# A two-block transformer on one core: down parts of the expert tiles loaded from ScalarE's queue, and the work behind the last expert in another order

## The chip, the cores and the metric

The kernel runs on one core of a Trainium2 chip. The metric is device time in microseconds (us) of one execution. The core has TensorE (matmuls), VectorE, ScalarE, GpSimd and SyncE; each runs its own list of instructions in order, and semaphores order them against each other. DMAs are issued by SyncE, ScalarE or GpSimd.

## The reference, cut to what matters

A block with two layers (a pooling and attention mixer, then a dense FFN in layer 0 and a mixture of experts in layer 1) is followed by a second block. The place of the change is the end of the first and the start of the second:

```python
def moe_swiglu(h, w_router, wg, wu, wd):            # 256 tokens, 8 experts, top 2
    gate = sum(one_hot(top_i, 8) * softmax(top_v))
    for e in range(8):                              # width 3584 = 28 chunks of 128
        y = y + gate[:, e:e+1] * swiglu(xt, wg[e], wu[e], wd[e])
...
x = x + moe_swiglu(rmsnorm(x, norm_ffn[1]), ...)
x = rmsnorm(x, final_norm)                          # end of block 1
# block 2, layer 0
h = modulate(rmsnorm_2(x, norm_g[0, 0]), sh1, sc1)
x = x + 0.5 * g1 * swiglu_2(h, ffn_w1[0, 0], ffn_w3[0, 0], ffn_w2[0, 0])
```

All values are float32. x is [256 tokens, 1024], held transposed in xT as 8 blocks of 128 x 256.

## The kernel before, in words

**Weights.** All weights stream from HBM as tiles of 128 x 3072 (1.5 MB) through `ring`, which has NS = 4 slots. For an FFN or an expert, a tile is one chunk of 128 hidden columns: its up part (2048 columns, 1 MB) and its down part (1024 columns, 0.5 MB), loaded by two DMAs. SyncE issues all of them in one loop over the tiles, alternately: an up part two tiles ahead after `up_free` (in the MoE: semaphore `up_used`), then the down part of tile i after `tile_used` has reached i - NS + 1. From expert 1 to 6 the tile's address is read from `order` (experts sorted by their token count), one `value_load` per expert.

**Products.** Each float32 operand is split in two parts: ScalarE writes the high part (`up_hi`, `down_hi`, L1161 and L1167), VectorE the rest (`up_lo`, `down_lo`, L1774 and L1781), and TensorE sums the products of parts. `down_lo` raises `tile_used`, `up_lo` raises `up_used`.

**One chunk of an expert.** TensorE: up of the next chunk (24 matmuls), a transpose, down of the chunk before. ScalarE: Silu (L1210), `rows_hi` (L1202), up_hi two chunks ahead, down_hi. VectorE: multiply (L1878), `rows_lo`, down_lo, up_lo two chunks ahead. Experts 2, 4 and 6 (`FEW_AT`) have at most 64 tokens and take four down products per chunk, the others six. In some chunks ScalarE also issues pieces of rows (64 KB): the results of the expert before to `slot_out` (L1239), and the token rows of the next one from `slot_rows` (L1247).

**Behind the experts.** Expert 7's result lies in PSUM banks 2 and 3, one per half of the 1024 columns. ScalarE copies half 0 to `ye` (after its table load, L1262 and L1265), VectorE half 1 (L1922); then TensorE multiplies ye with `scatter` (`scatter_last`, L2697) and VectorE adds the four banks to xT (L1927). The contributions of the other experts were added before. `head(5, half)` splits the first up part of the next FFN; it stands at chunk FX - 2 of expert 7 on both engines.

**Norm 5.** The final norm of block 1 and the first norm of block 2 are made in one step (`both`). ScalarE squares the 8 blocks of xT (L774), TensorE sums them over the partitions with a matmul by ones (L2131), ScalarE makes Ln and Exp (L759, L760) and raises `norm_root`. Then for each block k VectorE scales (L1344), ScalarE makes the high part (L807), VectorE the rest (L1352, `as_ready`). TensorE's `up(0)` of the FFN waits for as_ready block by block. In the other norms GpSimd first adds the squares of blocks 0 to 5 in pairs (L620), so that TensorE sums five blocks.

**Final squares.** The final norm's own sum is still needed for the residual: in norm 5 ScalarE also writes the squares of xT to hT (L810), GpSimd adds them in pairs (L721, `final_pairs`), and TensorE's `final_sum` (L2141), between up(0) and up(1), sums these; ScalarE waits for it in chunk 0. GpSimd issues the load of a row of c (L612, used by ScalarE at L1145) and of the first four `astream` blocks (L629) ahead of that.

## Time and profile before

| what | value |
|---|---|
| time, median of 3 runs | 2441.34 us (2438.36 to 2441.53) |
| profiled execution: time, span | 2436.53 us, 2434.8 us |
| mean granted TensorE clock | 0.999 of full speed |
| TensorE busy | 2410.2 us, 99% of the span |
| VectorE busy | 2043.3 us, 84% |
| ScalarE busy | 1512.0 us, 62% |
| GpSimd busy | 177.6 us, 7% |
| moved by DMA | 693.51 MB, mean 285 GB/s |

The experts run from about 405 to 1333 us. Busy shares are means over stages with different limits, so the rows further below are taken from single stretches. In a timeline row the first number is the start, the second the duration (from the first to the last of merged instructions), and the bracket is the idle time of the engine before it with what ended it. A letter q behind an engine's name is its sequencer.

### The profile page before, as it was taken

The numbers are of one execution on the slowest core, as the hardware profiler recorded it, in microseconds if no ns is written. First come the engines' busy times: TensorE is split into PE (matmuls) and PEld (weight loads), VectorE is DVE, ScalarE is ACT, GpSimd is POOL, SyncE is SP. The second block draws the span as 40 slices with busy tenths as digits, with TensorE's granted clock in tenths as the row PEclk, the third lists the DMA queues.
The fourth block names the chain that finished last, engine by engine and source line by source line (L and its number), as shares of the span: only waits on it lengthen the run. The fifth ranks groups of instructions, "written<-read, shape, count | busy, mean of one in ns | idle before, by whom it ended". The sixth has DMA issues, their size and how long they took to land.

```text
span 2434.8 us, 43980 instructions
## 1 busy us (share of the span) xinstructions
PE 2410.2 (99%) x17072; PEld 2199.2 (90%) x17072; DVE 2043.3 (84%) x2623; ACT 1512.0 (62%) x2091; POOL 177.6 (7%) x244
## 2 busy tenths in 40 slices
PE   9999999999999999999999999999999999999999
PEld 9999999998999999899988899988999899988998
DVE  5688867999999999999998899787888888787665
ACT  5644565777787778778876544567544544566443
POOL 2211020100000000000010111011011010010000
PEclk9999999999999999999999999999999999999999
DMA  7698554999999999999998788433787687432551
GB/s 290 229 354 313 193 186 182 387 391 379 371 399 416 374 383 399 405 370 392 402 416 334 259 312 298 152 130 122 285 319 277 233 320 286 147 122 95 208 185 76
DMA packets 135662, 693.51 MB, mean 285 GB/s; under 512 B 16113, under 2 KB 16241, under 8 KB 86769
## 3 DMA queue, kind: packets, MB, share of 16 engines
q1 hardware_dynamic: 109872, 598.79, 64.8%
q0 software_dynamic: 23280, 87.17, 9.3%
q10 hardware_dynamic: 2304, 4.72, 0.5%
q8 instruction: 139, 2.28, 0.4%
q14 instruction: 67, 0.54, 0.1%
HBM read 681.98 MB, written 11.40 MB: 285 GB/s over the span
## 4 chain that ended last, share of the span: by engine, by line
PE 90%; DVE 5%; ACT 3%; issue 1%; DMA 0%; POOL 0%; DVEq 0%; ACTq 0%; SPq 0%; POOLq 0%
PE ps L2510 17%; PE ps L2106 16%; PE ps L2107 16%; PE ps L2108 16%; PE ps L2673 11%; PE ps L2512 9%; DVE w_parts L1387 1%; PE ps L2131 1%; PE ps L2135 1%; PE ps L2638 1%; DVE w_parts L1774 1%; ACT w_parts L838 1%; DMA ring<-wstream 0%; DVE xT L1409 0%; PE ps L2378 0%
## 5 line engine op out<-in xcount | busy, mean ns | idle before, releaser
L2510 PE MATMUL ps<-a_parts,w_parts 128*128 128x512 f32 x1760 | 618.7, 393 | 1.4 <-DVE a_parts L1352 1.0
L1774 DVE TENSOR_TENSOR w_parts<-ring,w_parts 128x2048 fp32r<-128x2048 f32 x221 | 506.5, 2292 | 51.0 <-ACT w_parts L1161 44.0
L2106 PE MATMUL ps<-w_parts 128*96 128x256 f32 x1792 | 501.5, 280 | 1.1 <-DVE w_parts L1774 1.0
L2108 PE MATMUL ps<-w_parts 128*96 128x256 f32 x1792 | 498.3, 278 | 0.0
L2107 PE MATMUL ps<-w_parts 128*96 128x256 f32 x1792 | 498.0, 278 | 0.0
L2512 PE MATMUL ps<-a_parts,w_parts 128*128 128x256 f32 x1760 | 492.6, 280 | 0.0
L1161 ACT ACTIVATE w_parts<-ring 128x2048 fp32r<-128x2048 f32 x221 | 422.7, 1913 | 1.5 <-DMA ring<-wstream 1.3
L2510 PEld LDWEIGHTS ps<-a_parts,w_parts 128*128 128x128 f32 x1760 | 329.8, 187 | 75.3 <-issue 3.5
L2512 PEld LDWEIGHTS ps<-a_parts,w_parts 128*128 128x128 f32 x1760 | 332.4, 189 | 0.0
L2106 PEld LDWEIGHTS ps<-w_parts 128*96 128x96 f32 x1792 | 288.0, 161 | 27.0 <-issue 17.7
L2107 PEld LDWEIGHTS ps<-w_parts 128*96 128x96 f32 x1792 | 288.4, 161 | 9.0
L2108 PEld LDWEIGHTS ps<-w_parts 128*96 128x96 f32 x1792 | 288.1, 161 | 0.0
L1781 DVE TENSOR_TENSOR a_parts<-ring,a_parts 128x1024 fp32r<-128x1024 f32 x224 | 271.3, 1211 | 0.0
L1132 ACT ACTIVATE sm<-ps 128x512 f32<-128x512 f32 x110 | 65.4, 595 | 329.4 <-PE ps L2512 329.4
L2673 PE MATMUL ps<-a_parts,hid_hi 128*96 128x512 f32 (+1 forms) x896 | 259.8, 411 | 1.1 <-DVE a_parts L1781 1.1
L1691 DVE TENSOR_TENSOR w_parts<-ring,w_parts 128x2048 fp32r<-128x2048 f32 x100 | 229.3, 2293 | 28.3 <-ACT w_parts L1117 26.9
L2108 PE MATMUL ps<-hid_hi,w_parts 128*128 128x256 f32 x880 | 249.0, 283 | 0.0
L2106 PE MATMUL ps<-hid_hi,w_parts 128*128 128x256 f32 x880 | 247.4, 281 | 1.5 <-DVE hid_lo L1722 1.5
L2107 PE MATMUL ps<-hid_lo,w_parts 128*128 128x256 f32 x880 | 248.9, 283 | 0.0
L1167 ACT ACTIVATE a_parts<-ring 128x1024 fp32r<-128x1024 f32 x224 | 235.3, 1050 | 1.1 <-PE ps L2673 1.1
L2106 PE MATMUL ps<-a_parts,w_parts 128*128 128x256 f32 x784 | 229.7, 293 | 1.1 <-DVE a_parts L1357 0.7
L2107 PE MATMUL ps<-a_parts,w_parts 128*128 128x256 f32 x784 | 221.7, 283 | 0.0
(283 smaller groups left out, 4370.1 us busy)
## 6 DMA issues: line engine op xcount, KB each, us to landing
ring<-wstream SPq DMA_DIRECT2D x378, 1024.0 KB, 7.4
ring<-wstream SPq DMA_DIRECT2D x378, 512.0 KB, 7.0
proj<-astream POOLq DMA_DIRECT2D x144, 512.0 KB, 5.5
slot_rows<-branch POOLq DMA_DIRECT2D x7, 384.0 KB, 6.2
slot_out<-slot_rows POOLq DMA_DIRECT2D x1, 2688.0 KB, 11.7
sq<-slot_rows ACTq DMA_DIRECT2D x36, 64.0 KB, 5.5
slot_out<-pT ACTq DMA_DIRECT2D x36, 64.0 KB, 5.3
vtok<-crow POOLq DMA_DIRECT2D x3, 512.0 KB, 3.8
```

Source lines behind the costliest of these rows:

```text
L1132: nc.scalar.activation(sm[:, c % 2::2, :], gu[:, :, T:2 * T], ACT.Copy).then_inc(gu_copied, 1)
L1161: nc.scalar.activation(up_hi[:, n % 2, :], ring[:, s, 0:UP], ACT.Copy).then_inc(xup_hi, 1)
L1167: nc.scalar.activation(wd_hi[:, n % 2, :], ring[:, s, UP:TILE], ACT.Copy).then_inc(xdown_hi, 1)
L1691: nc.vector.tensor_tensor(w_lo[:, (q0 + c + 1) % 2, 0:UP], ring[:, (i0 + c + 1) % NS, 0:UP], w_hi[:, (q0 + c + 1) % 2, 0:UP], ALU.subtract)\
L1774: nc.vector.tensor_tensor(up_lo[:, n % 2, :], ring[:, s, 0:UP], up_hi[:, n % 2, :], ALU.subtract).then_inc(up_used, 1)
L1781: nc.vector.tensor_tensor(wd_lo[:, n % 2, :], ring[:, s, UP:TILE], wd_hi[:, n % 2, :], ALU.subtract).then_inc(signal, 1)
L2106: mm(o, stationary[0], moving[0], start=start, stop=False, skip_group_check=True)
L2107: mm(o, stationary[0], moving[1], start=False, stop=False, skip_group_check=True)
L2108: return mm(o, stationary[1], moving[0], start=False, stop=stop, skip_group_check=True)
L2510: mm(ps[:, bank, :], hi, a_parts[:, :, k, :], start=k == 0, stop=k == KB - 1, skip_group_check=True)
L2512: ins = mm(ps[:, bank, 0:T], lo, a_hi[:, k, :], start=False, stop=k == KB - 1, skip_group_check=True)
L2673: ins = mm(ps[0:rows, bank + half, :], h[:, b, 0:rows], w[:, b, half * D // 2:(half + 1) * D // 2], start=c == 0 and i == 0, stop=c == FX ...
```

## The change

- SyncE no longer issues the down parts of the tiles from the MoE's fifth to the fourth behind its last. ScalarE does (`down_load`), after down_hi of each chunk, with the same wait for tile_used, and reads `order` for itself.
- The last chunk's down product is written out (`down_last`): the four products without the weights' low part first, then half 0 (`xhalf_done`), then half 1.
- scatter_last starts when half 0 is in ye (`ye_half`), and waits for half 1 at its middle. The banks are taken in the order 2, 0, 1, 3.
- VectorE's head(5, 1) moves behind its copy of half 1.
- Norm 5 is summed like the other norms, with pairs from GpSimd.
- The final squares are made by GpSimd instead of ScalarE, ahead of the loads of c and astream.

```diff
@@ last_bank
-            return 2 * ((NE - 1 + j // 2) % 2) + j % 2
+            return (2, 0, 1, 3)[j]
@@ SyncE's loop
-                sp.wait_ge(tile_used, i - NS + 1)
-                load(i, False, True)
+                if not first <= i < after_moe + NS:
+                    sp.wait_ge(tile_used, i - NS + 1)
+                    load(i, False, True)
@@ GpSimd
-                if n == 5:
-                    pool.sem_inc(pair_ready, 3)
-                for i in range(0 if n == 5 else 3):
+                for i in range(3):
...
             norm(5)
             pool.wait_ge(x_ready, KB * 4)
-            row()
-            ada_first(1)
             for i in range(KB // 2):
+                for k in (2 * i, 2 * i + 1):
+                    nc.gpsimd.tensor_tensor(hT[:, k, :], xT[:, k, :], xT[:, k, :], ALU.mult).then_inc(final_sq, 1)
                 pool.wait_ge(final_sq, 2 * i + 2)
                 nc.gpsimd.tensor_tensor(hT[:, 2 * i, :], hT[:, 2 * i, :], hT[:, 2 * i + 1, :], ALU.add)\
                     .then_inc(final_pairs, 1)
+            row()
+            ada_first(1)
@@ ScalarE, norm 5
-                        if n == 5:
-                            nc.scalar.activation(hT[:, k, :], xT[:, k, :], ACT.Square).then_inc(final_sq, 1)
@@ ScalarE, new
+            def down_load(j):
+                i, (at, c) = STARTS[MOE_STAGE] + j, divmod(j, FX)
+                if 0 < at < NE - 1:
+                    if at not in first_tile:
...
+                        first_tile[at] = nc.scalar.value_load(order[0:1, RANK[at]:RANK[at] + 1],
...
+                    src = wstream[bass.ds(first_tile[at] + c, 1), :, UP:TILE].rearrange("a p n -> p (a n)")
+                else:
+                    src = wstream[i, :, UP:TILE]
+                act.wait_ge(tile_used, i - NS + 1)
+                act.dma_start(ring[:, i % NS, UP:TILE], src).then_inc(down_in[i % NS], 16)
@@ ScalarE, chunks of the experts and behind them
                             down_hi(n, r)
+                        if n:
+                            down_load(n - 1 + NS)
...
                 rows_hi(NE * FX - 1)
+                down_load(NE * FX - 1 + NS)
                 nc.scalar.preload_act_table_set("natural_log_exp_and_others")
-                act.wait_ge(xdown_done, NE * FX + 2)
+                act.wait_ge(xhalf_done, 1)
                 act.wait_ge(ye_out, ROWS_OUT[NE - 1])
-                nc.scalar.activation(ye[0:CAP, 0:512], ps[0:CAP, 2 * ((NE - 1) % 2), :], ACT.Copy).then_inc(ye_ready, 1)
+                nc.scalar.activation(ye[0:CAP, 0:512], ps[0:CAP, 2 * ((NE - 1) % 2), :], ACT.Copy).then_inc(ye_half, 1)
@@ VectorE
                             head(5, 0)
-                            head(5, 1)
...
                 nc.vector.tensor_copy(ye[0:CAP, 512:1024], ps[0:CAP, 2 * ((NE - 1) % 2) + 1, :]).then_inc(ye_ready, 1)
+                head(5, 1)
@@ TensorE
-                blocks = range(KB) if n == 5 else (0, 2, 6, 4, 7)
-                for k in blocks:
-                    if k < 6 and n != 5:
+                for k in (0, 2, 6, 4, 7):
+                    if k < 6:
...
+                def down_last(n):
...
+                    pe.wait_ge(xhid_lo, n + 3)
+                    for half in range(2):
+                        product(hid_hi, wd_hi, half, False)
+                        product(hid_lo, wd_hi, half, False)
+                    pe.wait_ge(tile_used, STARTS[MOE_STAGE] + n + 1)
+                    product(hid_hi, wd_lo, 0, True).then_inc(xhalf_done, 1)
+                    product(hid_hi, wd_lo, 1, True).then_inc(xdown_done, 1)
...
                     for d in range(KB):
+                        if d == KB // 2:
+                            pe.wait_ge(ye_ready, 2 * NE - 1)
...
-                down(NE * FX - 1, 0)
-                pe.wait_ge(ye_ready, 2 * NE)
+                down_last(NE * FX - 1)
+                pe.wait_ge(ye_half, 1)
```

In `moe_wide`, the branch for more than 96 tokens in one expert, ScalarE issues the down parts in the same way; the inputs here don't take it.

## Rows read from the trace of the kernel before

**Rows 1.** The page, part 1: busy us (share of the span) and instructions.

```profile
PE 2410.2 (99%) x17072; PEld 2199.2 (90%) x17072; DVE 2043.3 (84%) x2623; ACT 1512.0 (62%) x2091; POOL 177.6 (7%) x244
```

**Rows 2.** Busy time by stretch, expert 2; the last three are clock, DMA share, GB/s.

```profile
643.00:754.00 111.00, 110.90 (x835) 102.41 (x834) 107.24 (x117) 91.12 (x118) 0.00 (x0) 1.00 1.01 400
```

**Rows 3.** Timeline of one chunk of expert 2.

```profile
690.60 1.21 DVE L1781 TENSOR_TENSOR a_parts<-ring,a_parts 128x1024 fp32r<-128x1024 f32 x1
690.82 0.31 ACTq L1247 DMA_DIRECT2D sq<-slot_rows  x1
691.79 1.05 ACT L1167 ACTIVATE a_parts<-ring 128x1024 fp32r<-128x1024 f32 x1
...
693.55 0.27 ACT L1210 ACTIVATE sm<-ps 96x128 f32<-96x128 f32 x1 [0.71 <-PE ps L2108]
```

**Rows 4.** DMA issues of expert 2; waits of the MoE; chain and timeline around 940 us.

```profile
ring<-wstream SPq DMA_DIRECT2D x29, 1024.0 KB, 9.7
...
ACT w_parts L1161 <- DMA ring<-wstream: 1.3, 5, 0.4
...
935.14 11.39 DMA ring<-wstream
...
946.55 1.92 ACT L1161 ACTIVATE w_parts<-ring 128x2048 fp32r<-128x2048 f32 x1 [0.31 <-DMA ring<-wstream]
```

**Rows 5.** Timeline from expert 7's last chunk to scatter_last.

```profile
1330.14 1.28 ACT L1262 ACT_TABLE_LOAD   x1
...
1330.33 1.22 DVE L1781 TENSOR_TENSOR a_parts<-ring,a_parts 128x1024 fp32r<-128x1024 f32 x1
...
1333.34 0.59 ACT L1265 ACTIVATE pT<-ps 96x512 f32<-96x512 f32 x1 [1.92 <-PE ps L2673]
...
1334.08 3.72 PE L2697 MATMUL ps<-proj,pT 96*128 96x256 f32 x16 [0.78 <-DVE pT L1922]
```

**Rows 6.** Timeline of norm 5, from the last residual add to the first scaling.

```profile
1337.91 0.69 DVE L1927 TENSOR_TENSOR xT<-xT,ps 128x512 f32<-128x512 f32 x1 [0.18 <-PE ps L2697]
...
1340.52 1.23 DVE L1328 TENSOR_TENSOR w_parts<-ring,w_parts 128x1024 fp32r<-128x1024 f32 x1 [1.92 <-ACT w_parts L824]
...
1341.38 0.47 ACT L759 ACTIVATE pT<-ps,both 128x256 f32<-128x256 f32 x1 [0.90 <-PE ps L2131]
...
1342.34 0.88 DVE L1344 SCALAR_TENSOR_TENSOR sq<-xT,both,pT 128x256 f32<-128x256 f32 x2 [0.59 <-ACT pT L760]
```

**Rows 7.** Timeline of norm 8, the same steps, with GpSimd's pair adds.

```profile
1883.92 3.23 DVE L1409 SCALAR_TENSOR_TENSOR xT<-ps,hg,xT 128x256 f32<-128x256 f32 x8 [0.69 <-PE ps L2108]
...
1885.34 2.29 POOL L620 TENSOR_TENSOR sq<-sq 128x256 f32<-128x256 f32 x3 [9.08 <-ACT sq L774]
...
1888.93 0.47 ACT L759 ACTIVATE pT<-ps,vec 128x256 f32<-128x256 f32 x1 [0.38 <-PE ps L2131]
...
1889.88 0.88 DVE L1344 SCALAR_TENSOR_TENSOR sq<-xT,gs,pT 128x256 f32<-128x256 f32 x2
...
1896.37 0.48 DVE L1352 SCALAR_TENSOR_TENSOR a_parts<-sq,mod,a_parts 128x256 fp32r<-128x256 f32 x1 [0.19 <-ACT a_parts L807]
```

**Rows 8.** Timeline, GpSimd beside VectorE: in norm 5, and in norm 1.

```profile
1344.46 0.81 POOL L721 TENSOR_TENSOR hT<-hT 128x256 f32<-128x256 f32 x1 [2.84 <-ACT hT L810]
1344.59 0.96 DVE L1344 SCALAR_TENSOR_TENSOR sq<-xT,both,pT 128x256 f32<-128x256 f32 x1
...
98.49 4.17 POOL L620 TENSOR_TENSOR sq<-sq 128x256 f32<-128x256 f32 x3 [8.15 <-ACT sq L774]
```

**Rows 9.** Timeline, end of norm 5 and chunk 0 of the FFN.

```profile
1350.28 0.48 DVE L1352 SCALAR_TENSOR_TENSOR a_parts<-sq,mod,a_parts 128x256 fp32r<-128x256 f32 x1 [0.18 <-ACT a_parts L807]
...
1351.67 1.89 PE L2141 MATMUL ps<-hT,ones 128*128 128x256 f32 x8
...
1356.16 1.04 ACT L1145 ACTIVATE vtok<-vtok 128x1024 f32<-128x1024 f32 x1
```

**Rows 10.** The page, part 6: issues, KB each, median us to landing.

```profile
vtok<-crow POOLq DMA_DIRECT2D x3, 512.0 KB, 3.8
```

More of the change, by code:

```diff
@@ L326, in build @@
         ye_ready = sem("ye_ready")
+        xhalf_done = sem("xhalf_done")
+        ye_half = sem("ye_half")
         ys_ready = sem("ys_ready")
@@ L1167, in down_hi @@
                 nc.scalar.activation(wd_hi[:, n % 2, :], ring[:, s, UP:TILE], ACT.Copy).then_inc(xdown_hi, 1)
+            first_tile = {}
+            def down_load(j):
+                i, (at, c) = STARTS[MOE_STAGE] + j, divmod(j, FX)
+                if 0 < at < NE - 1:
+                    if at not in first_tile:
+                        if at == 1:
+                            act.wait_ge(order_ready, 1)
+                        first_tile[at] = nc.scalar.value_load(order[0:1, RANK[at]:RANK[at] + 1],
+                                                              min_val=STARTS[MOE_STAGE],
+                                                              max_val=STARTS[MOE_STAGE] + (NE - 1) * FX)
+                    src = wstream[bass.ds(first_tile[at] + c, 1), :, UP:TILE].rearrange("a p n -> p (a n)")
[3 more added lines that the diff above has]
+                act.dma_start(ring[:, i % NS, UP:TILE], src).then_inc(down_in[i % NS], 16)
             def moe_first():
@@ L1184, in moe_wide @@
                             .then_inc(sg_wide, 1)
+                        act.wait_ge(tile_used, c + (STARTS[MOE_STAGE] + 1))
+                        act.dma_start(ring[:, (STARTS[MOE_STAGE] + j) % NS, UP:TILE],
+                                      wstream[bass.ds(c + (STARTS[MOE_STAGE] + NS), 1), :, UP:TILE]
+                                      .rearrange("a p n -> p (a n)")).then_inc(down_in[(STARTS[MOE_STAGE] + j) % NS], 16)
                 head(5, 0)
@@ L2676, in down, with product @@
                     ins.then_inc(xdown_done, 1)
+                def down_last(n):
+                    b, bank = n % 2, 2 * (n // FX % 2)
+                    def product(h, w, half, stop):
+                        return mm(ps[0:CAP, bank + half, :], h[:, b, 0:CAP], w[:, b, half * D // 2:(half + 1) * D // 2],
+                                  start=False, stop=stop, skip_group_check=True)
+                    pe.wait_ge(xhid_lo, n + 3)
[5 more added lines that the diff above has]
+                    product(hid_hi, wd_lo, 1, True).then_inc(xdown_done, 1)
                 def turn_rows(n_e, half):
```

## Prediction

> **What bounds the kernel now.** I read the page first, then busy time by stretch, the timeline of one chunk of an expert, and the timeline from the last expert to the second chunk of the FFN behind it. The page says that TensorE is busy 99% of the span [rows 1]: whatever does not shorten or lengthen TensorE's own sequence or its few gaps costs nothing. In expert 2 of the MoE, one of the three with few tokens, TensorE has 110.90 of 111 us, VectorE 107.24, ScalarE 91.12, and the DMA share is 1.01 at 400 GB/s [rows 2]. Three resources are full there at once, so the move of the down loads cannot speed up the experts; it can only remove or add waits. Behind the experts there is no such cover: from the last expert's end TensorE waits for a copy, for a norm and for VectorE's and ScalarE's 16 small operations on the input. That is where the other edits lie.
>
> **Change 1, the down parts of 223 tiles.** SyncE issued the up part (1 MB) and the down part (0.5 MB) of each tile alternately; now ScalarE's sequencer waits for tile_used and issues the down part. In one chunk VectorE's down_lo (which frees the slot) ends at 690.60+1.21 = 691.81. ScalarE's sequencer runs ahead of its engine: the DMA of a row piece, which stands behind down_hi (L1167) in the program, was issued at 690.82, before L1167 started at 691.79 [rows 3]. The sequencer will therefore stand in the new wait until 691.81, issue in some 0.3 us (0.31 for the piece) and be free at about 692.2. The next instruction it must dispatch is the Silu that started at 693.55 after 0.71 us of idle time; the engine itself has work until 692.84. Queued behind the wait are, in some chunks, a row piece (0.31 more: 692.5) and the copies of ye; both stay ahead of 693.5. Cost of the issue: 0. If that cover were gone (an issue of over 1.3 us), the Silu and with it VectorE and TensorE would be late by the excess in each chunk. The up parts are no earlier, since SyncE's next up part waits for up_used, which VectorE gives after the same down_lo.
>
> What is left is the transfers. An up part lands 9.7 us after its issue in expert 2, and in the whole MoE ScalarE waited for the ring 5 times, 1.3 us in all, 0.4 at most [rows 4]. These 1.3 us are the most that can be gained. The loss: up and down parts are now in two queues. Before, an up part was served ahead of the down part issued after it; now they share. If the up part must wait for all of it, it lands later by 0.5 MB at 400 GB/s [rows 2] = 1.3 us. The latest that holds nothing up is read from one of those waits: an up part issued at 935.14 landed after 11.39 us and held ScalarE for 0.31 [rows 4], so 11.1. 9.7+1.3 = 11.0 just holds at the median and misses above it. A miss is paid once per stretch of full DMA, since the slots shift with it: three experts, at most 1.3 each = 3.9 us. I take 0 between -1.3 and +3.9, because the queue's order moves bytes, not their number. [...]
>
> **Change 2, the last chunk of the last expert (down_last) and scatter_last.** Four of its six products no longer wait for the low part of the weights, which VectorE finished at 1330.33+1.22 = 1331.55. TensorE would be through with half 0 at about 1332.3 instead of 1333.3. But ScalarE now has the wait for the same down_lo ahead of its table load: that load ran 1330.14 to 1331.42 under cover [rows 5], and will run from 1331.55+0.31 = 1331.9 to 1333.2. The copy of half 0 (0.59) then ends at 1333.8, and scatter_last starts at about 1333.9 instead of 1334.08, when it waited for VectorE's copy of half 1. Gain 0.15; without the late table load it would be 1.1. VectorE's copy of half 1 and the moved head(5, 1) (some 1.2) end by 1334.6, ahead of the first add at 1335.35: 0.
>
> **Change 3, norm 5 with pairs.** Before, TensorE summed eight blocks of squares; from the end of VectorE's last residual add (1337.91+0.69 = 1338.60) to ScalarE's Ln (1341.38) it took 2.78 us [rows 6]. Norm 8 already uses pairs added by GpSimd and five blocks: from 1883.92+3.23 = 1887.15 to 1888.93 it takes 1.78 [rows 7]. Gain 1.0. The three adds on GpSimd (2.29 with their waits) stand beside PSUM-fed adds on VectorE and cost nothing there [rows 7].
>
> **Change 4, the final squares go from ScalarE to GpSimd.** ScalarE's squares weren't on the path. GpSimd's operations are: VectorE's 16 operations from norm_root to the last piece of input (L1344, L1352) take 1889.88 to 1896.37+0.48 = 6.97 us in norm 8, where GpSimd rests [rows 7], and 1342.34 to 1350.28+0.48 = 8.42 in norm 5 [rows 6, 9], where GpSimd makes four adds. The cause is in the rows: GpSimd's add at 1344.46 (0.81), then VectorE's L1344 at 1344.59 takes 0.96 instead of 0.48 [rows 8]; this happens at three of the four adds, 3 x 0.49 = 1.45 = 8.42-6.97, the whole difference. The two exclude each other when VectorE has both inputs in SBUF. Norm 1 shows it on longer operations: three adds on GpSimd took 4.17 us beside VectorE's L1312 (both inputs in SBUF) [rows 8], where three cost 2.29 beside PSUM-fed adds in norm 8; I read that as turns, one operation each. [...]
>
> Now the count. GpSimd gets 8 squares and 4 adds, back to back, as soon as the pair adds are done (about 1339.3, as x is complete at 1338.5). Two squares fit before L1328. That operation (1340.52, 1.23) [rows 6] waits for the second square, ends near 1341.9, and the first add, queued behind it, takes its turn ahead of the first L1344: that one gets the port at about 1342.4, where the Ln that is 1.15 us earlier (0.15+1.0) would have let it start at 1341.2. So it starts as before (1342.34), and changes 2 and 3 are eaten. The nine operations left take turns with VectorE's 16: 6.97 + 9 x 0.49 = 11.4, against 8.42. The last piece of input comes 3.0 us later, at about 1353.8, and TensorE's up(0) ends at 1354.7 instead of 1351.67. GpSimd's last pair is done after nine more turns of 0.49 plus one VectorE operation (6.97/16 = 0.44), 8.4 us after 1342.4, 1350.8: ahead of final_sum, which therefore just moves by 3.0. The row of c, issued behind it, lands at about 1350.8+0.6+3.8 = 1355.2 [rows 10], and ScalarE needs it (L1145) at 1356.16+3.0 [rows 9]: 0, and the ada loads behind it have until their first use a chunk later. From final_sum on TensorE has its chunks as before, and nothing gives the 3.0 back.
>
> **Sum.** 0 (experts) + 3.0 (behind them, with -1.15 already in it) = +3.0 us. The profiled execution took 2436.53 us (span 2434.8) and would take 2439.5; the median of before is 2441.34, 4.8 above the profiled one, and I add to that: 2444.3.
>
> **Rivals.** (A) My forecast, own range 2442 to 2447: it needs strict turns; if GpSimd gets in only at six of nine, it is +1.5. (B) The turns hardly happen, because the squares fall in VectorE's waits for ScalarE: then 1.15 is gained, and so are the three delays of before (1.45): -2.6, 2438.7. Against it: three of four adds hit. (C) The split queues bring tiles late where DMA is full: +3.9 more, 2448.2, slower. Place: ScalarE's L1161 waiting for the ring in experts 2, 4 and 6; it decides once up parts land over 11.1 us after issue (now 9.7), and up parts that wait for 1.3 us of down parts come to 11.0. A longer issue on ScalarE would show in the same chunks. (D) The 4.8 us by which the timed runs lie above the profiled one are waits for the ring of the same kind, and a queue of their own removes them: 2444.3-1.3-4.8 = 2438.2, and with (B) 2432.6, faster. For it speaks only that spread; in the profile such waits are 1.3 us. (E) Down parts by themselves change nothing and the tail nets zero: inside (A) and (B).
>
> **Numbers.** About 0.2% (4.9 us) is what a measurement of this kernel tells from no change: 2436.5 and 2446.2 are the bounds. A 0.50 (same but for a twelfth), B 0.18 (same, a tenth of it faster), C 0.22 (nearly all slower), D 0.10 (most of it faster). That makes faster 0.10, same 0.64, slower 0.26. The likeliest single time is A's, 2444.3. The range takes in B with 1.7 below it and C with 0.8 above: 2437 to 2449; left out are D's lower part and a C with dearer issues, 0.2 together.
>
> **What would show it.** In the profile after: ACTq issues of ring by the new line some 0.3 us long, right behind each down_lo; the Silu's idle time near 0.7 still. L1262's table load after 1331.5, and scatter_last's start only 0.1 to 0.2 earlier against the last down_lo. From the last residual add to Ln 1.8 instead of 2.8. Eight to nine of the L1344/L1352 group with 0.9 us instead of 0.48, and 11 us from the first to the last of them. The prediction is wrong if the chain takes 7 to 9 us in spite of GpSimd's twelve operations, or if waits of ScalarE for the ring in the MoE add up to more than 2 us or to none while the experts' stretches change length.

## The result and the profile after

The changed kernel takes 2453.67 us, the median of 6 runs (2452.59 to 2457.3), against 2440.07 (2438.36 to 2441.53) for the kernel before beside it: ratio 1.0061, 95% interval 1.0051 to 1.0072. It is slower by 0.6%. The medians lie 13.6 us apart. The profiled execution took 2452.59 us, with a span of 2450.9, 16.1 more than before.

The page of the changed kernel, parts 1 and 3 (queue: packets, MB, share of 16 engines; q1 is SyncE's queue, q10 ScalarE's):

```profile
PE 2413.4 (98%) x17066; PEld 2198.4 (90%) x17066; DVE 2046.1 (83%) x2623; ACT 1509.5 (62%) x2083; POOL 184.7 (8%) x255
...
q1 hardware_dynamic: 77616, 481.34, 52.6%
q10 hardware_dynamic: 34560, 122.18, 12.9%
```

The same two queues on the page of the kernel before:

```profile
q1 hardware_dynamic: 109872, 598.79, 64.8%
...
q10 hardware_dynamic: 2304, 4.72, 0.5%
```

TensorE is busy 3.2 us longer than before [rows 1] and the span grew by 16.1, so most of the loss is idle time. Some 117 MB went from one queue to the other, which held only the 72 row pieces before: 2304/72 = 32 packets each, and (34560-2304)/224 = 144 for a down part.

**Where the time went.** ScalarE's first copy of `ye` stands at the same chunk of every expert, so its starts divide the MoE. In the changed kernel (timeline of ScalarE):

```profile
534.29 0.58 ACT L1256 ACTIVATE pT<-ps 96x512 f32<-96x512 f32 x1
654.43 0.58 ACT L1256 ACTIVATE pT<-ps 96x512 f32<-96x512 f32 x1
767.44 0.58 ACT L1256 ACTIVATE pT<-ps 64x512 f32<-64x512 f32 x1
887.39 0.59 ACT L1256 ACTIVATE pT<-ps 96x512 f32<-96x512 f32 x1
999.04 0.58 ACT L1256 ACTIVATE pT<-ps 64x512 f32<-64x512 f32 x1
```

Before, the same five stood at 529.82, 649.96, 759.15, 879.12 and 988.48. The third stretch, expert 2, was 109.19 us and is 113.01; the second, expert 1, is 120.14 in both. Worked out in this way for every kernel of this study (expert 0 against the first Silu of the MoE, which stood 0.3 to 4.0 us later than before in these single executions, in all but e5 ahead of any code that the kernels differ in; from 300 to 400 us the granted clock was 0.97 in the changed kernel and 0.98 before):

| kernel | expert 0 | experts 2, 4, 6 | waits for the ring | time, ratio to before |
|---|---|---|---|---|
| changed | +3.2 | +3.8, +2.3, +4.1 | 20.1 us at L1168 (down) | 2453.67, 1.0061 |
| e1 down parts alone | +3.8 | +3.7, +3.2, +4.3 | 25.0 us, down | 2452.42, 1.0057 |
| e4 pieces on SyncE | +1.7 | +3.3, +2.0, +2.9 | 20.1 us, up | 2448.83, 1.0042 |
| e5 up parts in two DMAs | +2.1 | +3.6, +3.1, +3.8 | 21.8 us, up | 2453.03, 1.0057 |
| e8 without pieces | +3.3 | -0.3, -0.4, 0.0 | none | 2442.16, 1.0014 |
| e11 pieces on GpSimd | 0.0 | +1.1, +1.0, +1.4 | 6.0 us up, 3.3 down | 2442.83, 1.0015 |

Experts 1, 3 and 5 stayed within 0.2 us of before in all of them. Not all of the waits stand in experts 2, 4 and 6: of e4's 20.1 us 5.4 are in expert 0, and of e5's 21.8 us 6.1 are in experts 0 and 7. For the changed kernel the sum is 1.3 (ahead of the MoE) + 3.2 + 10.2 + 1.4 (behind it) = 16.1 us, the whole difference of the spans. The first 1.3 us aren't a cost of the change.

**Experts 2, 4 and 6.** Busy time by stretch and DMA of the changed kernel, 643 to 754 us (the last three of the first line are clock, DMA share, GB/s; then queues; then issues with KB and median us to landing):

```profile
643.00:754.00 111.00, 107.76 (x804) 98.51 (x803) 103.55 (x114) 87.47 (x115) 0.00 (x0) 1.00 1.00 389
...
q1 hardware_dynamic: 3868, 28.17, 64.8%
q10 hardware_dynamic: 4270, 14.94, 34.9%
...
ring<-wstream SPq DMA_DIRECT2D x28, 1024.0 KB, 8.3
ring<-wstream ACTq DMA_DIRECT2D x27, 512.0 KB, 8.4
slot_out<-pT ACTq DMA_DIRECT2D x6, 64.0 KB, 8.7
sq<-slot_rows ACTq DMA_DIRECT2D x6, 64.0 KB, 12.6
```

DMA is as full as before, at 389 GB/s instead of 400 [rows 2]. On average the up parts come sooner, 8.3 us instead of 9.7 [rows 4]. The row pieces come later, 12.6 instead of 5.5. The average of the down parts hides the place that matters. Waits of the whole MoE (us in total, times, longest), then ScalarE's timeline, and the queues and issues of 712 to 724 us, where the incoming pieces are:

```profile
ACT a_parts L1168 <- DMA ring<-wstream: 20.1, 15, 2.2
ACT sm L1233 <- DMA slot_rows<-vtok,slot_of: 5.1, 1, 5.1
PEld ps L2722 <- DMA sq<-slot_rows: 4.2, 3, 1.8
```

```profile
716.13 1.06 ACT L1168 ACTIVATE a_parts<-ring 128x1024 fp32r<-128x1024 f32 x1 [0.51 <-DMA ring<-wstream]
716.30 0.34 ACTq L1186 DMA_DIRECT2D ring<-wstream  x1
716.67 0.45 ACTq L1272 DMA_DIRECT2D sq<-slot_rows  x1
...
721.13 1.06 ACT L1168 ACTIVATE a_parts<-ring 128x1024 fp32r<-128x1024 f32 x1 [1.65 <-DMA ring<-wstream]
```

```profile
q1 hardware_dynamic: 418, 3.04, 68.5%
q10 hardware_dynamic: 425, 1.43, 32.9%
...
ring<-wstream SPq DMA_DIRECT2D x3, 1024.0 KB, 10.6
ring<-wstream ACTq DMA_DIRECT2D x3, 512.0 KB, 14.7
```

The late pieces hold TensorE too, 4.2 us in three waits for the token rows. All 15 waits for the ring are of down_hi, five in each of the three experts, right behind the chunks whose ScalarE queue carries a down part and an incoming row piece. The outgoing pieces (chunks 3 and on), queued behind down parts in the same way, were followed by no such wait here; in e1 and e6 some stand behind them too. At the incoming pieces a down part needs 14.7 us; before, up and down parts needed 11.0 and 10.5 in the same window.

The incoming pieces also lower the rate, with the DMA share at 1.00 or more throughout. By stretches of 6 us of expert 2 it was 357 to 378 GB/s before (694 to 712 us) and 367 to 378 in the changed kernel (700 to 730 us), against 396 to 410 and 401 to 416 between 700 and 730 in the same two kernels without pieces (e7 and e8 below). So the low rate isn't new, but it lasts 30 us instead of 18, as the pieces land later. By my estimate the 12 us more, at some 30 GB/s less, are worth 0.9 us of the 3.8.

The issue itself is 0.34 us, and the Silu behind it waits for nothing new.

**Expert 0.** Timeline of the changed kernel: ScalarE's sequencer stands, ahead of its first incoming piece, in the wait for the four scatters of token rows by GpSimd, and VectorE behind it. These scatters landed in 14.9 us in the median, 11.6 before.

```profile
462.43 0.34 ACTq L1272 DMA_DIRECT2D sq<-slot_rows  x1
...
462.87 0.27 ACT L1233 ACTIVATE sm<-ps 96x128 f32<-96x128 f32 x1 [5.13 <-DMA slot_rows<-vtok,slot_of]
...
463.18 0.28 DVE L1904 TENSOR_TENSOR sm<-sm,ps 96x128 f32<-96x128 f32 x1 [4.06 <-ACT sm L1233]
```

**Behind the experts.** Timeline of the changed kernel from the last down_lo to the final sum; it answers to [rows 5, 6, 8, 9]:

```profile
1344.90 1.22 DVE L1807 TENSOR_TENSOR a_parts<-ring,a_parts 128x1024 fp32r<-128x1024 f32 x1
...
1346.52 1.28 ACT L1288 ACT_TABLE_LOAD   x1 [1.82 <-DVE a_parts L1807]
...
1347.81 0.59 ACT L1291 ACTIVATE pT<-ps 96x512 f32<-96x512 f32 x1
...
1352.29 0.69 DVE L1953 TENSOR_TENSOR xT<-xT,ps 128x512 f32<-128x512 f32 x1 [0.18 <-PE ps L2740]
...
1355.17 0.47 ACT L762 ACTIVATE pT<-ps,both 128x256 f32<-128x256 f32 x1 [0.31 <-PE ps L2156]
...
1356.13 1.61 DVE L1370 SCALAR_TENSOR_TENSOR sq<-xT,both,pT 128x256 f32<-128x256 f32 x2
...
1358.29 0.79 POOL L722 TENSOR_TENSOR hT<-hT 128x256 f32<-128x256 f32 x1
1358.41 0.94 DVE L1370 SCALAR_TENSOR_TENSOR sq<-xT,both,pT 128x256 f32<-128x256 f32 x1
...
1366.27 0.48 DVE L1378 SCALAR_TENSOR_TENSOR a_parts<-sq,mod,a_parts 128x256 fp32r<-128x256 f32 x1 [0.18 <-ACT a_parts L810]
...
1367.66 1.89 PE L2166 MATMUL ps<-hT,ones 128*128 128x256 f32 x8
```

Counted from the start of the last down_lo (1330.33 before, 1344.90 here), scatter_last starts after 3.56 us instead of 3.75. Ln follows the last residual add by 1355.17-1352.98 = 2.19 us instead of 2.78. The chain of VectorE's 16 operations takes 1366.75-1356.13 = 10.62 instead of 8.42. The second Ln, behind the final sum, comes after 24.69 instead of 23.27: +1.42.

### The profile page after: what moved, and what is told of

Read it like the earlier page. It is cut to its first block, busy times and chain, and to the rows that moved or that the text cites. A ratio compares the mean times of both kernels' runs of the same rounds, so it can differ in the third digit from the quotient of the medians.

```text
span 2450.9 us, 43990 instructions
## 1 busy us (share of the span) xinstructions
PE 2413.4 (98%) x17066; PEld 2198.4 (90%) x17066; DVE 2046.1 (83%) x2623; ACT 1509.5 (62%) x2083; POOL 184.7 (8%) x255
## 2 busy tenths in 40 slices
DMA packets 135661, 693.51 MB, mean 283 GB/s; under 512 B 16112, under 2 KB 16240, under 8 KB 86768
## 3 DMA queue, kind: packets, MB, share of 16 engines
q10 hardware_dynamic: 34560, 122.18, 12.9%
## 4 chain that ended last, share of the span: by engine, by line
PE 84%; DVE 6%; DMA 4%; ACT 3%; issue 1%; POOL 1%; ACTq 0%; DVEq 0%; POOLq 0%
PE ps L2535 16%; PE ps L2132 15%; PE ps L2133 15%; PE ps L2134 15%; PE ps L2698 9%; PE ps L2537 8%; DMA ring<-wstream 3%; DVE w_parts L1800 1%; DVE w_parts L1413 1%; DMA slot_rows<-vtok,slot_of 1%; PE ps L2160 1%; PE ps L2156 1%; PE ps L2663 1%; ACT w_parts L839 1%; ACT w_parts L1162 1%
## 5 line engine op out<-in xcount | busy, mean ns | idle before, releaser
L1168 ACT ACTIVATE a_parts<-ring 128x1024 fp32r<-128x1024 f32 x224 | 235.5, 1051 | 21.4 <-DMA ring<-wstream 20.1
```

Of the source, the lines that this page charges most:

```text
L1168: nc.scalar.activation(wd_hi[:, n % 2, :], ring[:, s, UP:TILE], ACT.Copy).then_inc(xdown_hi, 1)
```

## The experiments

**1. Each half alone.** The tail is all that stands behind the last expert. e1 has the down loads on ScalarE and the old tail. e2 keeps the down loads with SyncE and has the whole new tail. e3 is e2 with the final squares on ScalarE again.

```diff
@@ e2, e3 against the changed kernel
-                if not first <= i < after_moe + NS:
-                    sp.wait_ge(tile_used, i - NS + 1)
-                    load(i, False, True)
+                sp.wait_ge(tile_used, i - NS + 1)
+                load(i, False, True)
...
-                        if n:
-                            down_load(n - 1 + NS)
@@ e3 in addition
-                for k in (2 * i, 2 * i + 1):
-                    nc.gpsimd.tensor_tensor(hT[:, k, :], xT[:, k, :], xT[:, k, :], ALU.mult).then_inc(final_sq, 1)
...
+                        if n == 5:
+                            nc.scalar.activation(hT[:, k, :], xT[:, k, :], ACT.Square).then_inc(final_sq, 1)
```

> Only the down parts move to ScalarE's queue; everything behind the experts is as before. If the loss comes from the transfers (my reading of the profile after), the experts end 14 to 15 us later than before (4.5 in expert 0, 3 to 4 each in experts 2, 4 and 6, none in 1, 3, 5) and the time rises by 13 to 15 us. If the new order behind the experts caused part of it, the time rises by less than 12. If ScalarE's sequencer were held by the issues themselves, experts 1, 3 and 5 would be longer too.

> Only the new order behind the experts; SyncE issues all loads as before. From the last low part of expert 7 to the end of final_sum the changed kernel took 1.4 us more than before; without ScalarE's wait for tile_used ahead of its table load, that load is covered again and scatter_last starts some 0.9 earlier. So +0.5 us against before (between -0.5 and +1.5). By my prediction's count it would be +2.1 (3.0 less 0.9). If the order matters for the experts, their end moves.

> As the run with the new order alone, but ScalarE makes the final squares again and GpSimd only adds them in pairs, after its loads of c and astream. If GpSimd and VectorE take turns at inputs in SBUF, the 16 operations L1344/L1352 take about 8.4 us as before and not 10.6; with the earlier scatter (1.1) and the shorter sum (0.6 to 1.0) final_sum ends 1.5 to 2 us earlier than before, so -1.5 to -2 us. If the 10.6 came from something else (a late norm_root, ScalarE's parts), they stay above 10 and the time is that of the run before.

Measured: e1 2452.42 us, ratio 1.0057 [1.0043, 1.0071]; e2 2439.36, 1.0005 [0.9995, 1.0014]; e3 2436.27, 0.9992 [0.9983, 1.0001]. The down loads alone make nearly the whole loss; the new tail alone can't be told from no change, nor, just, can e3. From down_lo to the second Ln e1 takes 23.37 us, e2 23.71 and e3 22.16, against 23.27. So in these single executions the tail's edits without GpSimd's squares gain 1.1 us (I had expected 1.5 to 2), and the squares cost 1.6.

**2. The row pieces in SyncE's queue (e4).** The pieces are issued by SyncE, behind its waits of the same chunk. From here on three theories are tested against each other. By theory 1 that load queue falls behind which carries more packets in a chunk than the other. By theory 2 a piece holds up what stands behind it in its own queue, whatever the other carries. By theory 3 two load queues together move fewer bytes.

```diff
+            def row_pieces(n_e, c):
+                if n_e and 3 <= c < 3 + pieces(n_e - 1):
...
+                    sp.dma_start(slot_out[...], ye[a:a + PIECE, :]).then_inc(ye_out, 16)
+                if n_e < NE - 1 and 12 <= c < 12 + pieces(n_e + 1):
...
+                    sp.dma_start(rows[a:a + PIECE, :], slot_rows[...]).then_inc(rows_in, 16)
```

> The changed kernel, but the row pieces are issued by SyncE behind its up parts, so that ScalarE's queue holds nothing but down parts. An up part and a down part are 144 packets each, a piece 32. [...] Theory 3 (two load queues move fewer bytes at all): the loss stays 3 to 4 us and both kinds are late. In expert 0 SyncE, not ScalarE, waits for slot_rows: with the ring ahead of it the 4.5 us shrink to 0 to 2.

Measured: 2448.83 us, 1.0042 [1.0026, 1.0057]. Waits of the MoE:

```profile
ACT w_parts L1184 <- DMA ring<-wstream: 20.1, 17, 1.7
```

The wait moved with the pieces, from the down to the up parts. In 700 to 712 and 712 to 724 us up parts need 13.6 and 14.4 us, and down parts 9.3 and 10.0. So the down part isn't late as such: that queue is late which carries the pieces.

**3. More packets in SyncE's queue (e5), a later wait in expert 0 (e6).**

```diff
@@ e5, SyncE's load (the waits for tile_in count twice as much)
-                    sp.dma_start(ring[:, s, 0:UP], tile(i, 0, UP)).then_inc(tile_in[s], 16)
+                    for h in range(2):
+                        sp.dma_start(ring[:, s, h * D:(h + 1) * D], tile(i, h * D, (h + 1) * D)).then_inc(tile_in[s], 16)
@@ e6, ScalarE
-                        if not last and 12 <= c < 12 + pieces(n_e + 1):
-                            if c == 12:
+                        start = 12 if n_e else 14
+                        if not last and start <= c < start + pieces(n_e + 1):
+                            if c == start:
```

> The changed kernel, with each up part (1 MB) loaded by SyncE in two DMAs of 128 rows of 4 KB instead of one of 8 KB rows: the same bytes, and twice as many packets in SyncE's queue (some 288 in a chunk instead of 144, against 144 of a down part, or 176 with a row piece, in ScalarE's). [...] Theory 2 (a row piece itself, of 32 short rows, holds up what stands behind it in its queue, whatever the other queue does): the down parts still land in 13 to 15 us there and the waits at L1168 stay. Theory 3 (two load queues move fewer bytes together): the sum of the waits stays near 20 us wherever they stand, and the time stays at 2452 to 2455. Time by theory 1: 2446 to 2453, as it moves lateness and removes some; by theory 2: 2452 to 2456.

> The changed kernel, but in expert 0 the row pieces of the next expert, and ScalarE's wait for the token rows in HBM ahead of the first of them, stand at chunk 14 instead of 12 (all other experts keep 12). My reading of the profile after: expert 0's 4.5 us are ScalarE's sequencer standing 5.1 us in that wait, because the scatters of the token rows land in 14.9 us instead of 11.6. If that is right, the wait is nearly gone, the first copy of ye of expert 1 starts at 529.8 to 530.5 in the profile instead of 534.3, the later stretches keep their length (113.0, 111.7 and 113.0 us in experts 2, 4 and 6), and the time falls by 3.5 to 4.5 us to about 2449.5. Rival: expert 0 is late because full DMA queues delay its own tiles (the wait for token rows only shows it), then the start moves by less than 1.5 us and the time by as little.

Measured: e5 2453.03 us, 1.0057 [1.0040, 1.0073]; e6 2460.8, 1.0085 [1.0069, 1.0102]. Waits of the MoE in e5:

```profile
ACT w_parts L1163 <- DMA ring<-wstream: 21.8, 22, 2.7
```

In e5 the pieces are still behind the down parts, yet no down part is waited for: a piece doesn't hold up its own queue by itself. In 700 to 712 us the down parts landed in 8.5 us and the halves of the up parts in 11.8. So it depends on what the other queue carries, as theory 1 has it; theory 2 falls. The total stayed near 20 us all the same, as theory 3 has it, so e5 left theories 1 and 3 open. One of its waits, 1.5 us in chunk 13 of expert 7, stands behind GpSimd's gathers of the results and not behind row pieces, so other transfers can make SyncE's queue late as well.

e6 missed in time, because my edit ran into a deadline that I had not looked up: TensorE's gather of the next expert's rows stands at a fixed chunk. Waits of the MoE in e6:

```profile
ACT a_parts L1168 <- DMA ring<-wstream: 26.5, 25, 2.2
PEld ps L2723 <- DMA sq<-slot_rows: 9.9, 2, 8.5
```

What it was for, it showed: ScalarE's wait for the scatters is gone, and from the 13th to the 16th Silu of expert 0 it takes 12.81 us, as before the change (12.80), against 16.02 in the changed kernel. That wait cost 3.2 us.

**4. Without the row pieces (e7, e8), and GpSimd off the chain (e9).** e7 and e8 leave out the pieces from expert 2 on, so that stale rows are used; e7 is the kernel before and e8 the changed one. e9 is e3 without GpSimd's pair adds of the final squares.

```diff
@@ e7, e8 (the pieces of slot_rows alike, with n_e and rows_in)
+                            if n_e > 1:
+                                act.sem_inc(ye_out, 16)
+                            else:
+                                act.dma_start(slot_out[...], ye[a:a + PIECE, :]).then_inc(ye_out, 16)
@@ e9, GpSimd
-            for i in range(KB // 2):
-                pool.wait_ge(final_sq, 2 * i + 2)
-                nc.gpsimd.tensor_tensor(hT[:, 2 * i, :], hT[:, 2 * i, :], hT[:, 2 * i + 1, :], ALU.add)
@@ e9, TensorE's final_sum
-                for i in range(KB // 2):
+                for k in range(KB):
```

> The kernel before, with the row pieces left out from expert 2 on: the results of experts 1 to 6 are not written to slot_out, and the token rows of experts 2 to 7 are not read (those of expert 1 are used again); everything else is kept. It gives the ground for the next kernel. Theory: TensorE bounds the experts and waits 1.3 us for the ring, so the stretches stay within 0.5 us of before (odd experts 120.0, even ones 109.2), with fewer bytes moved; the time stays within 2 us of before. Rival: the pieces cost something before the change too, then experts 2, 4 and 6 get shorter by over 0.5 us each.

> The changed kernel with the same row pieces left out. Theory 1 (the loss of 10.2 us in experts 2, 4 and 6 comes from the row pieces, 32 packets more in the queue that also carries the down parts): the waits of ScalarE for the ring go from 20.1 us to under 3 us, those stretches go back to 109 to 109.5 us, and the time falls by 9 to 11 us against the changed kernel, to 2443 to 2445. Theory 3 (two load queues together move less, or bring tiles late, whatever else is in them): the stretches stay at 111.5 to 113 us and the waits near 20 us, the time at 2452 to 2454. In between, both have a part. Expert 0's 3.2 us (ScalarE's wait for the token rows) stay in either case.

> The down parts stay with SyncE, the reordered tail is kept with the final squares on ScalarE, and GpSimd makes no pair adds of the final squares: TensorE sums all eight blocks of squares in the final sum (16 matmul instructions instead of 8). Theory (each GpSimd operation that meets VectorE's 16 operations costs it one turn): the chain from the first L1344 to the last L1352 takes 6.97 us, as in norm 8, instead of 8.42, and none of the 16 takes 0.9 us. Rival: the delays have another cause (the 16 operations are slower in norm 5 for themselves), then it stays at 8.4. The final sum grows by 1.6 to 1.9 us (8 more instructions at 0.2 to 0.24 each), so that the time is that of the kernel with the pair adds within 1 us: 2435.5 to 2437.5.

Measured: e7 2437.84 us, 0.9994 [0.9985, 1.0004]; e8 2442.16, 1.0014 [1.0004, 1.0023]; e9 2437.51, 0.9993 [0.9984, 1.0002]. In e8 ScalarE waits for the ring not once, and the three experts take 108.9 us each, as in e7 (109.0, 108.9, 108.9). e8's issues of 643 to 754 us:

```profile
ring<-wstream SPq DMA_DIRECT2D x29, 1024.0 KB, 8.2
ring<-wstream ACTq DMA_DIRECT2D x28, 512.0 KB, 8.2
```

So two load queues by themselves cost nothing: theory 3 falls, and with it rival C in the form in which I gave it (up parts that wait for down parts). The 1 MB parts and the 0.5 MB parts land equally fast. The loss of the changed kernel needs the pieces, and it needs the split: the kernel before has the pieces too, and waits for the ring 1.3 us [rows 4]. Expert 0's 3.3 us stay in e8, as expected.

In e9 no operation of the chain takes over 0.49 us; first and last of it in the timeline:

```profile
1344.72 0.88 DVE L1339 SCALAR_TENSOR_TENSOR sq<-xT,both,pT 128x256 f32<-128x256 f32 x2 [0.75 <-ACT pT L755]
...
1351.20 0.48 DVE L1347 SCALAR_TENSOR_TENSOR a_parts<-sq,mod,a_parts 128x256 fp32r<-128x256 f32 x1 [0.18 <-ACT a_parts L802]
1352.48 3.33 PEld L2135 LDWEIGHTS ps<-hT,ones 128*128 128x128 f32 x16
1352.59 3.62 PE L2135 MATMUL ps<-hT,ones 128*128 128x256 f32 x16
```

That is 1351.68-1344.72 = 6.96 us. By the number of GpSimd's operations on the final squares the chain took 6.96 (none), 8.42 (4; e3 and before), 10.28 (12; e2) and 10.62 (12; changed); of the 12, nine or ten fall beside it. The final sum grew from 1.89 to 3.62 us, which takes all that the chain gained over e3 (1.46) back.

**5. The row pieces in a queue of their own (e10, e11).** Up parts stay with SyncE and down parts with ScalarE; GpSimd issues the pieces, behind the same tile_used.

```diff
@@ GpSimd, behind its scatters; ScalarE's pieces are taken out
+                for n_e in range(NE):
+                    for c in range(FX):
+                        if c == 3 or 3 < c < 3 + PIECES or 12 <= c < 12 + PIECES:      # e10
+                        if n_e and 3 <= c < 3 + pieces(n_e - 1) or n_e < NE - 1 and 12 <= c < 12 + pieces(n_e + 1):      # e11
+                            pool.wait_ge(tile_used, STARTS[MOE_STAGE] + n_e * FX + c)
...
+                            nc.gpsimd.dma_start(slot_out[...], ye[a:a + PIECE, :]).then_inc(ye_out, 16)
...
+                            nc.gpsimd.dma_start(rows[a:a + PIECE, :], slot_rows[...]).then_inc(rows_in, 16)
```

> The changed kernel with the row pieces issued by GpSimd at the same chunks (it waits for the same tile_used), so that they have a queue of their own again, as they had before the change; up parts stay with SyncE and down parts with ScalarE. All bytes of the changed kernel are moved. [...] Theory 4 (with two load queues any pieces beside them take too much, as three queues share where two did, and up and down parts come late together): the waits for the ring stay at 15 us or more, at L1162 and L1168 alike, experts 2, 4 and 6 stay at 111 to 113 us, and only expert 0's 3.2 us come back: 2449 to 2451.

> The kernel with the row pieces on GpSimd once more; GpSimd now waits for tile_used only at chunks in which it has a piece to issue. In the first form it also waited at chunks without one, up to chunk 17 of expert 7, so that its gather of the experts' results began late and VectorE stood 11.2 us for it in expert 7. Expected of theory 1: expert 7's stretch goes from 127.7 back to 116 us, expert 0 stays at no loss, experts 2, 4 and 6 keep the 0.4 to 1.8 us each that they lost in the first form (2.9 in all, against 10.2 in the changed kernel), and the tail keeps its 1.4: 2442 to 2444.5, some 10 to 11 us under the changed kernel. Theory 4 would have the loss of some 10 us in experts 2, 4 and 6 come back elsewhere: 2449 to 2452.

Measured: e10 2454.66 us, 1.0065 [1.0053, 1.0078], above even the 2449 to 2451 of theory 4. Experts 0, 2, 4 and 6 lost little, as theory 1 has it when neither load queue has more packets (0, +0.6, +0.4, +1.8), but expert 7 took 11.7 us more, since my loop held back GpSimd's gather of the results. Its waits:

```profile
DVE proj L1876 <- DMA proj<-slot_out,slot_of: 11.2, 1, 11.2
...
ACT w_parts L1181 <- DMA ring<-wstream: 5.5, 10, 0.9
```

e11 without that fault: 2442.83 us, 1.0015 [1.0006, 1.0025], as expected. Its waits of the MoE, and its issues of 643 to 754 us:

```profile
ACT w_parts L1181 <- DMA ring<-wstream: 6.0, 11, 0.9
ACT a_parts L1187 <- DMA ring<-wstream: 3.3, 9, 0.6
```

```profile
slot_out<-pT POOLq DMA_DIRECT2D x6, 64.0 KB, 5.8
sq<-slot_rows POOLq DMA_DIRECT2D x6, 64.0 KB, 6.2
```

With all its bytes moved, the changed kernel loses 3.5 us in the three experts instead of 10.2 and nothing in expert 0. The pieces land in 6 us again, and lateness is spread over both parts, under 1 us each time. Theory 4 falls. So does another rival, that the lower rate beside the pieces makes the loss by itself: in 700 to 724 us e11 moved 351 to 384 GB/s, no more than the changed kernel, and loses a third as much.

**What follows.** Put together, who is late is who has more packets in its queue in a chunk with a piece. Packets are counted here as on the page: 144 for a part, 32 for a piece, 288 for an up part in two DMAs.

| kernel | SyncE's queue | ScalarE's | late |
|---|---|---|---|
| changed | 144 (up) | 176 (down, piece) | down |
| e4 | 176 (up, piece) | 144 (down) | up |
| e5 | 288 (half up, half up) | 176 (down, piece) | up |
| e8 | 144 (up) | 144 (down) | none |
| e11 | 144 (up) | 144 (down; piece with GpSimd) | both, little |

The packets say who was late, but not how two full queues share the DMA. In 712 to 724 us of the changed kernel the late queue, ScalarE's, got 425 packets of 843, and in the same window of e4 the late one, SyncE's, got 454 of 890: half each time. In e5 the late one, SyncE's, got 698 of 1201 in 700 to 712 us and 815 of 1250 in 712 to 724, far over half. Equal shares of bytes are excluded too, as the late queue of the changed kernel got 1.43 MB of 4.47. So neither division fits all three kernels, and by what rule the queues are served isn't shown here. What is shown is that the split and the pieces make the loss together.

## Why the prediction was wrong

I forecast 2444.3 (2437 to 2449), most likely no change; it is 2453.67, slower.

**Change 1, the term "I take 0 between -1.3 and +3.9": the step that failed.** It carried 0 into the sum, and measures +13.4 in the profile (10.2 in experts 2, 4 and 6, 3.2 in expert 0), and e1 alone gives 1.0057. The cost of the issue was right: 0.34 us, and experts 1, 3 and 5, where a chunk has 4.3 us instead of 3.9 (in expert 1 up parts land in 7.8 us and down parts in 7.5), didn't change. What failed is the transfers, in three places. (a) In one queue the parts landed in the order of their issue (before: the up part issued at 690.53 us after 9.5 us, the down part issued at 691.98 after 9.2). I let them share from now on and left the row pieces out of the sum, though I had listed them behind the wait; e8 shows that without them the term is 0, as I took it, and e11 that most of it goes when they have another queue. (b) The ceiling ("A miss is paid once per stretch of full DMA", at most 1.3 us each) was no bound: the pieces renew the lateness chunk by chunk, five waits of up to 2.2 us per expert. That "the queue's order moves bytes, not their number" is true of the 10 us too, as both kernels move 693.51 MB: what came late was the part that was needed next. (c) ScalarE's wait for the token rows stood in the same stream, and I never asked how close it was to ending last. GpSimd's scatters got slower beside a second full queue (14.9 us instead of 11.6), and ScalarE's wait for them cost 3.2 us. e8 keeps it without any ring wait; in e6 and e11, where it stands two chunks later or in GpSimd's stream, ScalarE loses nothing there.

Rival C named the right mechanism family, split queues that bring tiles late where DMA is full, but its place (L1161, up parts) and its price (+3.9) were those of another case. The place was L1168, and the price 10.2. My test for a wrong prediction, waits for the ring of over 2 us in all, did fire: 20.1. The other, a chain of 7 to 9 us, did not: 10.62.

**Change 2, -0.15: right.** scatter_last starts 0.19 us earlier against the last down_lo, and the late table load (1346.52, behind 1.82 us of idle) is what keeps it from 1.1: in e2, whose table load isn't late, the start comes 1.16 us earlier (2.59 instead of 3.75).

**Change 3, -1.0: too large.** The step from the last add to Ln went from 2.78 to 2.19, a gain of 0.59, and in e2 and e3 it was 2.55 and 2.80. In e9 it was 2.94, so the shorter sum alone gained nothing there; in e8 and e11, which have the changed kernel's late table load, it was 2.20 and 2.19. Norm 8, from which I took 1.78, gets its last blocks singly, norm 5 two by two [rows 6, 7]. By the view of that line TensorE waited for GpSimd's pairs 1.2 us in the changed kernel and 2.7 in e3; why more in e3 isn't settled.

**Change 4, chain 8.42 to 11.4, starting as before: right in kind, too long.** Turns were taken by nine or ten operations, as counted, but one costs 0.35 to 0.47 us (0.83 to 0.95 instead of 0.48), not 0.49 each; 10.62-6.96 = 3.66 us in all. The chain began 0.78 us earlier against down_lo (0.19 of change 2 and 0.59 of change 3), where I had GpSimd's queued operations eat both, and the pair at its start took 1.61 instead of 0.88. That the two exclude each other when VectorE has both inputs in SBUF is my reading of durations. In the changed kernel VectorE's operations took 0.83 to 0.95 us each while GpSimd was at work, and 0.47 to 0.48 from 1364.04 on, as GpSimd's last add ended at 1363.84; in e9, with nothing of GpSimd beside the chain, it took 6.96. In norm 8 of the kernel before, VectorE's eight PSUM-fed adds took 0.48 us each, with GpSimd's adds beside them and without, and those took 0.73 us each; in norm 1, beside L1312, the median of GpSimd's three was 1.70. No run shows a turn of 0.49 us for each of nine operations, the term in my sum.

**Sum of the tail, +3.0: measured +1.4.** By that number the forecast would have been 2436.53+1.4+4.8 = 2442.7, no nearer. Also, the 4.8 us by which the runs shown lay above the profiled one shrank to 3.5 with six runs, and the changed kernel's median lies only 1.1 above its own profiled execution; a constant offset was no good model for that spread. Two slips moved nothing: the down parts that changed queues are 224 and not 223, and 3 x 0.49 is 1.47, not 1.45.

**Rivals.** B (turns hardly happen) fell. D (a queue of its own removes waits for the ring) went the other way: 1.3 us became 20.1. That the changed parts net zero (E) holds for the tail alone: e2, 1.0005.

## What to carry to other kernels

One queue that holds loads in the order of their deadlines is a schedule. When it is split between two engines, nothing in the program keeps that order between the two queues: up and down parts landed in 11.0 and 10.5 us before, and in 10.6 and 14.7 in the same window of the changed kernel. Where DMA is full, draw up what each queue carries chunk by chunk, small transfers too: in the rows above the one with more packets fell behind. Small transfers with a deadline did best in a queue without large ones (5.5 to 6.2 us here, against 8.7 and 12.6). And before a full queue is added, look for waits on other DMAs (here GpSimd's scatters, in ScalarE's stream) that ended just in time.

## What the runs showed of the hardware

- A row piece of 64 KB landed in 5.5 us when only its like was in its queue, beside a full queue of loads (before); behind 0.5 MB parts it took 8.7 us out to HBM and 12.6 in from it (changed); through GpSimd's queue 5.8 and 6.2 (e11).
- While row pieces came in from HBM, the rate fell from some 405 GB/s (e7 and e8, 396 to 417) to between 351 and 384 at a full DMA share, whichever queue carried them (expert 2 before, changed, e4, e11).
- Of two load queues, the late one got half of the packets and not half of the bytes in the changed kernel (712 to 724 us: 425 of 843 packets, 1.43 of 4.47 MB) and half of the packets in e4 (454 of 890), but 698 of 1201 and 815 of 1250 packets in e5, where SyncE's transfers were 0.5 MB like ScalarE's.
- Two load queues at once moved as much as one while no pieces were about (e8: both parts in 8.2 us, experts at 108.9 us, 401 to 417 GB/s from 694 to 730 us; e7 with one: 108.9 to 109.0 us, 396 to 410 GB/s). Four GpSimd scatters took 14.9 us beside them instead of 11.6 (changed, e8), 12.6 in e5, and 15.1 in e10, where they only held up GpSimd.
- GpSimd's operations on 128x256 float32 cost VectorE's chain 0.49 us for each delayed operation when 3 are (before and e3: 8.42 us against 6.96 in e9), and 0.35 to 0.47 when nine or ten follow each other (e2: 10.28, changed: 10.62).
